# Down projection turned, feed-forward tile stationary, final norm by token rows, ones-matmuls ahead of the first tile and first weight tiles in halves

## The chip, the cores and the metric

The kernel runs on the 8 cores of one Trainium2 chip. No core talks to another: each computes 256 of the 2048 output tokens, and for them it recomputes the keys and values of everything that comes before. The metric is the device time of the slowest core in microseconds, as the median of three runs.

## The reference

One block of a streaming encoder on 2064 frames (16 meta frames and 2048 tokens) with 1024 channels, all in float32. An attention with a forget gate (8 heads of 64) and four trailing-mean pools feed an output projection. A convolution-gated MLP of width 2688 follows, and a last RMSNorm:

```python
z = rmsnorm(h, norm1_g) @ w_in                 # q, k, v, f_logit, u
a = forgetting_attention(q, k, v, f_logit)     # softmax(q.k/8 + F[t] - F[s]), s <= t
p = multiscale_pool(u, w_pool, pool_scale)     # windows 2, 4, 8, 16
h = h + concat([a, p]) @ w_out
up = causal_dwconv(rmsnorm(h, norm2_g) @ w_up, conv_w, conv_b)      # 3 taps
gate, val = up[..., :2688], up[..., 2688:]
h = h + (silu(gate) * val) @ w_down
y = rmsnorm(h, normf_g)
return y[:, 16:]
```

## The kernel before, in words

**Layout.** Activations lie with channels on the 128 partitions and tokens along the free side: `h2` is 128 x 8 channel tiles x 260 tokens (two sets of 128 own tokens, with 2 halo tokens ahead of each for the convolution). Every float32 product is made of three fp32r products (`PASSES`: hi x hi, hi x lo, lo x hi). So each operand exists as a pair: ScalarE writes the `hi` part (`split_hi`), VectorE or GpSimd subtracts it from the source to get `lo` (`split_lo`). Some products (sums with a matrix of ones, the weighting of the values, transposes through an identity) take plain float32 operands; TensorE runs each such product as two instructions.

**Order of the work.** The kernel is written by engine: five blocks (`sync`, `gpsimd`, `scalar`, `vector`, `tensor`) hold each engine's instructions in the order in which it runs them, and semaphores join them. Nothing reorders them, so an instruction that waits holds up all that stands behind it in its own block. The stages are:

1. Projections of the own tokens (`project`, L1385): four query tiles `q0..q3`, then four pool tiles `u0..u3`, each 24 products of 260 or 292 columns. The first weight tiles and the first input half are what TensorE waits for at the start. `squares`, `add_squares` (two adds that halve 8 channel tiles to 4 and then 2) and `stats` (L1399: a product with ones for each of the 2 tiles left) give the norm's sums. `factors` (L981) makes mean, root and reciprocal.
2. Values of all frames in 8 blocks (`values`, L1411), each followed by `stats` of a block to come; then keys in 5 column blocks (`keys`, `last_keys`) of 416 or 400 columns.
3. Attention, head by head (loop at L1606). For each of 17 key tiles `n` TensorE makes two score products (`scores`, L1523), the product that weighs the values of tile n-3 (`weigh`, L1540), and, at places given by `MAX_HALVES` (L158), the products from which VectorE takes the maxima of the next head (`maxima`, L1480). `turn` and `spread` at n = 12 and 14 transpose and broadcast these maxima. ScalarE makes the exponentials (`exps`, L739) and, between them, the `hi` part of later heads' keys (`key_hi`, L728), whose first chunk for head h+2 stands behind the last exponential of head h (L843). In the last head the sums are inverted and spread (`reciprocals`, `spread_sums`, at the `n` of `INV_AT`, L163), and the attention output is normalised and split (`cat_split`, `cat_lows`).
4. Output projection (`mix`, L1559), residual and second norm.
5. MLP in 21 steps of the hidden width (`MLP`, L75 to 78): `gate`, `value` and the `down` tile of two steps before. `up_tile` is 24 products of 260 columns. `down_tile` (L1655) is 24 products of 256 columns: the weights are the stationary operand, 128 output channels at a time, and the hidden tile `hid` moves past them. The sums stay in five banks (`y_ps`) over all 21 steps.
6. End (L1347 to L1372 on VectorE, L930 to L944 on ScalarE, L634 on GpSimd, L1684 to L1702 on TensorE, L523 on the DMA queue): VectorE adds the residual to each part of the sums, ScalarE squares, GpSimd adds pairs of channel tiles, TensorE sums over channels by 1-column products with ones, ScalarE takes the root, VectorE the reciprocal, which is laid on a diagonal and spread over the partitions by another product; VectorE multiplies, and four stores leave.

The few lines of the turned product, as they stand before:

```python
for m in range(KT):                       # 8 tiles of output channels
    part = y_sums(m, m + 1)               # 128 channels x 256 tokens
    for y, (a, b) in enumerate(PASSES):
        mm = nc.tensor.matmul(part, w.part(a)[:, m * P:(m + 1) * P], hid[j % 2].part(b)[:, :], ...)
```

Of the kernel before, what the change touches and what calls it, by code (L numbers as in the profile page):

```python
# [64 lines left out]
for _name, _n in (("g1", KT), ("g2", KT), ("gf", KT), ("p_scale", GROUPS), ("inv_halo", GROUPS * SETS),  # L65
# [44 lines left out]
def raw_uses(i):  # L110
    return sum(raw_slot(j) == raw_slot(i) for j in range(i + 1))
# [7 lines left out]
def lo_count(i):  # L119

    return sum(lo_on_vector(j) == lo_on_vector(i) for j in range(i + 1))
# [36 lines left out]
MAX_HALVES = [[x for x in range(NS) if 1 + x * 20 // NS == half] for half in range(2 * NS)]  # L158
# [4 lines left out]
INV_AT = [1, 2, 4]  # L163
# [5 lines left out]
CAT_ORDER = [0, 1, 2, 4, 5, 6, 7, 3]  # L169
Y_PARTS = [(0, 2), (2, 4), (4, 6), (6, 7), (7, 8)]  # L170
Y_ORDER = [0, 2, 3, 1]
# [13 lines left out]
EARLY_ITEMS = 5  # L185

# [12 lines left out]
def tile_sets(ap):  # L199

    return ap.rearrange("p k (s c) -> p k s c", s=SETS)

# [9 lines left out]
def encoder_block(nc, i_, out):  # L212
    with ExitStack() as ctx:
# [17 lines left out]
        root_tok = sb("root_tok", [P, 2])  # L231
# [9 lines left out]
        def region(size, *layouts):  # L241
# [53 lines left out]
        sqf = cat32[:, :, 0:OWN]  # L295

        (x_raw, x_sq), (Q1, Q2), (x_own, hid) = region(
# [3 lines left out]
            lambda at: (sb("x_own", [P, KT, QN], F32, at), [pair(f"hid{s}", [P, OWN], at) for s in range(2)]))  # L301
# [9 lines left out]
        map_ps, out_ps, up_ps, y_ps = bank[4:6], bank[0:3], [bank[2], bank[0], bank[1]], bank[3:8]  # L311
        root_ps, factor_ps = bank[0], bank[1]


        small_landed, own_landed = sem("small_landed"), sem("own_landed")
        xo_landed, x_landed = ([sem(f"{n}{half}") for half in range(2)] for n in ("xo_landed", "x_landed"))
# [29 lines left out]
        dn_done, y_done, y_added, sqf_done, sqf_added, statf_done = (sem(n) for n in (  # L346
            "dn_done", "y_done", "y_added", "sqf_done", "sqf_added", "statf_done"))
        rootf, rstdf, diagf_done, spreadf_done, y_gained, y_gained_late, y_normed = (sem(n) for n in (
            "rootf", "rstdf", "diagf_done", "spreadf_done", "y_gained", "y_gained_late", "y_normed"))
        y_stored = [sem(f"y_stored{m}") for m in range(KT // 2)]  # L350
# [14 lines left out]

        def lo_sem(i):
            return (w_lo_dve if lo_on_vector(i) else w_lo_pool), lo_count(i)
# [53 lines left out]
        def own(k0, k1):  # L421

            return tile_sets(h2[:, k0:k1, :])[:, :, :, HALO:SN]
# [1361 lines left out]
```

## Time and profile before

| | us |
|---|---|
| median of 3 runs | 567.0 |
| the three runs | 566.96, 567.0, 582.27 |
| the profiled execution, its own time | 566.67 |
| its span on the slowest core (core 7) | 564.9 |
| spans of the eight cores | 562.9 to 564.9 |
| TensorE busy with products | 541.3 |
| VectorE busy | 403.9 |
| ScalarE busy | 310.6 |
| GpSimd busy | 82.9 |

The profile is that of core 7. Times are counted from the first instruction; the execution's own time is 1.8 us longer than the span. A product's record is longer than its share of the engine, because products overlap: the distance from one start to the next (below: the pitch) is what counts. L-numbers are lines of the kernel before. PEld is TensorE's loading of the stationary operand.

### The profile page before, as it was taken

The numbers are of one execution on the slowest core, as the hardware profiler recorded it, in microseconds if no ns is written. First come the engines' busy times: TensorE is split into PE (matmuls) and PEld (weight loads), VectorE is DVE, ScalarE is ACT, GpSimd is POOL, SyncE is SP. The second block draws the span as 40 slices with busy tenths as digits, with TensorE's granted clock in tenths as the row PEclk, the third lists the DMA queues.
The fourth block names the chain that finished last, engine by engine and source line by source line (L and its number), as shares of the span: only waits on it lengthen the run. The fifth ranks groups of instructions, "written<-read, shape, count | busy, mean of one in ns | idle before, by whom it ended". The sixth has DMA issues, their size and how long they took to land.

```text
span 564.9 us, 10691 instructions; the slowest of 8 cores (562.9 to 564.9 us)
## 1 busy us (share of the span) xinstructions
PE 541.3 (96%) x4092; PEld 527.7 (93%) x4092; DVE 403.9 (71%) x750; ACT 310.6 (55%) x604; POOL 82.9 (15%) x65
## 2 busy tenths in 40 slices
PE   1999999999999999999999999999999999999994
PEld 1999999999999999988888889999999999999993
DVE  4797566776376545466666665879999999889845
ACT  6665567773766232077878767673445444443533
POOL 1000000001695001054445230000000000000001
PEclk9999999999999999999999999999999999999996
DMA  8943234241253420311321162746677676555302
GB/s 228 333 173 80 87 98 143 82 136 25 83 151 93 119 74 4 91 39 39 93 59 39 39 185 84 202 129 199 193 210 208 205 201 203 187 171 181 99 2 74
DMA packets 29490, 71.17 MB, mean 126 GB/s; under 512 B 2560, under 2 KB 17024, under 8 KB 28800
## 3 DMA queue, kind: packets, MB, share of 16 engines
q1 hardware_dynamic: 29440, 70.49, 43.0%
q8 instruction: 33, 0.54, 0.4%
q14 instruction: 17, 0.14, 0.1%
HBM read 65.20 MB, written 1.05 MB: 117 GB/s over the span
## 4 chain that ended last, share of the span: by engine, by line
PE 93%; DVE 2%; DMA 1%; ACT 1%; issue 1%; POOL 0%; POOLq 0%; SPq 0%; DVEq 0%
PE bank L1380 45%; PE bank L1426 17%; PE bank L1664 10%; PE bank L1546 8%; PE bank L1493 3%; PE bank L1537 3%; PE bank L1536 2%; DMA raw<-in_w_q 1%; PE bank L1408 1%; PE bank L1510 1%; PE bank L1477 1%; ACT K L736 1%; PE bank L1503 0%; DVE first_lo L952 0%; DVE sums L1063 0%
## 5 line engine op out<-in xcount | busy, mean ns | idle before, releaser
L745 ACT ACTIVATE prob<-bank,gate 128x260 f32<-128x260 f32 (+3 forms) x136 | 56.3, 424 | 40.3 <-PE bank L1537 19.0
L1426 PE MATMUL bank<-WV_hi,xT_hi 128*128 128x260 f32 x272 | 78.2, 288 | 0.0
L1426 PE MATMUL bank<-WV_hi,xT_lo 128*128 128x260 f32 x272 | 77.0, 283 | 0.0
L1426 PE MATMUL bank<-WV_lo,xT_hi 128*128 128x260 f32 x272 | 76.7, 282 | 0.0
L1546 PE MATMUL bank<-prob,V 128*65 128x260 f32 (+3 forms) x272 | 68.3, 334 | 0.0
L1380 PE MATMUL bank<-xk_hi,WK_hi 128*128 128x416 f32 (+1 forms) x160 | 56.6, 354 | 0.0
L1380 PE MATMUL bank<-xk_lo,WK_hi 128*128 128x416 f32 (+1 forms) x160 | 55.6, 347 | 0.0
L1380 PE MATMUL bank<-xk_hi,WK_lo 128*128 128x416 f32 (+1 forms) x160 | 55.5, 347 | 0.0
L1426 PEld LDWEIGHTS bank<-WV_hi,xT_hi 128*128 128x128 f32 x272 | 51.2, 188 | 0.2
L1426 PEld LDWEIGHTS bank<-WV_lo,xT_hi 128*128 128x128 f32 x272 | 51.1, 188 | 0.2
L1426 PEld LDWEIGHTS bank<-WV_hi,xT_lo 128*128 128x128 f32 x272 | 51.2, 188 | 0.0
L1493 PE MATMUL bank<-Q,K 128*128 128x260 f32 (+3 forms) x136 | 45.0, 334 | 1.7 <-ACT K L736 1.7
L1536 PE MATMUL bank<-Q,K 128*128 128x260 f32 (+3 forms) x136 | 46.0, 338 | 0.0
L700 ACT ACTIVATE xk_hi<-raw,small 128x416 fp32r<-128x416 f32 (+1 forms) x40 | 24.9, 639 | 34.0 <-PE bank L1380 23.4
L1285 DVE SCALAR_TENSOR_TENSOR cv<-up,small,cv 128x256 f32<-128x256 f32 x84 | 40.6, 485 | 2.9
L968 DVE SCALAR_TENSOR_TENSOR xk_lo<-raw,small,xk_hi 128x416 fp32r<-128x416 f32 (+1 forms) x40 | 27.6, 718 | 17.7 <-ACT xk_hi L700 17.5
L1380 PE MATMUL bank<-xg_hi,slot_a_hi 128*128 128x260 f32 x136 | 38.8, 285 | 0.0
L1380 PE MATMUL bank<-xg_lo,slot_a_hi 128*128 128x260 f32 x136 | 38.5, 283 | 0.0
L1380 PE MATMUL bank<-xg_hi,slot_a_lo 128*128 128x260 f32 x136 | 38.3, 282 | 0.0
L1537 PE MATMUL bank<-Q,K 128*128 128x260 f32 (+3 forms) x136 | 37.9, 279 | 0.0
L573 POOL TENSOR_TENSOR K<-K 64x2064 fp32r<-64x2064 f32 x7 | 32.3, 4617 | 31.9 <-ACT K L736 31.8
L924 ACT ACTIVATE hid_hi<-cv 128x256 fp32r<-128x256 f32 x21 | 8.8, 419 | 50.0 <-DVE cv L1296 50.0
(249 smaller groups left out, 1710.1 us busy)
## 6 DMA issues: line engine op xcount, KB each, us to landing
raw_late<-in_w_gate SPq DMA_DIRECT2D x21, 512.0 KB, 3.3
raw_late<-in_w_value SPq DMA_DIRECT2D x21, 512.0 KB, 4.4
raw_late<-in_w_down SPq DMA_DIRECT2D x21, 512.0 KB, 3.8
x_raw<-in_xb SPq DMA_DIRECT2D x14, 512.0 KB, 5.1
raw<-in_xk SPq DMA_DIRECT2D x32, 208.0 KB, 2.9
K<-K SPq DMA_DIRECT2D x8, 516.0 KB, 4.2
raw_late<-in_w_out SPq DMA_DIRECT2D x5, 512.0 KB, 8.0
raw_first<-in_w_u SPq DMA_DIRECT2D x4, 512.0 KB, 15.8
```

What stands on the lines that cost most here:

```text
L573: nc.gpsimd.tensor_tensor(K1[h % 2][rows, :], K32[rows, h // 2, :], K2[h % 2][rows, :].bitcast(F32), ALU.subtract).then_inc(klo_done, 1)
L700: nc.scalar.activation(to.hi[:, 0:n], key_raw(x), ACT.Copy, scale=const("g1", k)).then_inc(xkhi_done, 1)
L745: nc.scalar.activation(prob[s % PROBS][:, c0:QN], score_ps[s % 3][:, c0:QN], ACT.Exp, scale=SCALE, bias=gate[:, n, h:h + 1]).then_inc(exp_ ...
L968: nc.vector.scalar_tensor_tensor(to.lo[:, 0:n], key_raw(x), const("g1", k), to.hi[:, 0:n].bitcast(F32), ALU.mult, ALU.subtract).then_inc(x ...
L1285: nc.vector.scalar_tensor_tensor(sets(to[:, :]), sets(up[w][:, :])[:, :, tap:SET + tap], t[tap], sets(to[:, :]), ALU.mult, ALU.add).then_i ...
L1380: mm = nc.tensor.matmul(dst, w.part(a)[:, w0 + k * P:w0 + (k + 1) * P], moving(b, k), start=first and x == 0 and y == 0, stop=last and x = ...
L1426: mm = nc.tensor.matmul(v_ps[v % 4][:, 0:VH], x.part(a)[:, k, cols], WV.part(c)[:, w0:w0 + VH], start=k == 0 and y == 0, stop=k == KT - 1 ...
L1493: mm = nc.tensor.matmul(ps[:, c0:QN], K2[h % 2][:, k0:k0 + P], Q2[:, h, c0:QN], start=True, stop=True)
L1536: nc.tensor.matmul(ps[:, c0:QN], K2[h % 2][:, k0:k0 + P], Q2[:, h, c0:QN], start=True, stop=False)
L1537: mm = nc.tensor.matmul(ps[:, c0:QN], K1[h % 2][:, k0:k0 + P], Q1[:, h, c0:QN], start=False, stop=True)
L1546: nc.tensor.matmul(o_ps[h % 2][0:VD, c0:QN], V32[:, n, h, :], prob[s % PROBS][:, c0:QN], start=n == 0, stop=True, skip_group_check=True).t ...
L1664: mm = nc.tensor.matmul(part, w.part(a)[:, m * P:(m + 1) * P], hid[j % 2].part(b)[:, :], start=j == 0 and y == 0 and (m % 2 == 0 or m == K ...
```

## The change

- **Down projection.** `hid` becomes the stationary operand, 128 tokens of one set at a time, and 512 columns of the weights move: 12 products of 512 columns a tile in place of 24 of 256. The sums now have tokens on the partitions and lie in four banks, one for each set and half of the channels (`Y_BANKS`).
- **Residual.** VectorE's adds at the end go. In their place TensorE puts `h2` into the four banks ahead of the first down tile: 16 plain float32 products of 128 columns with the identity.
- **Final norm.** With tokens on the partitions, ScalarE squares a bank and sums it along its row in one instruction; root and reciprocal are of one column; the gains come as rows (`gf_rows`, a new 512 KB input, loaded behind `x_own`). The sum over channels by products, the diagonal, its spreading and GpSimd's adds go. Stores are rows of 512 values.
- **Start.** 19 products of ones by ones stand ahead of all others on TensorE. `q0` and `q1` are loaded and split in halves of 512 columns; only the 8 gain columns of `small` are loaded ahead of them, the rest later. The split of `u1` moves ahead of the first norm's factors on ScalarE and VectorE, and `stats(1)` behind `u3`.
- **Sums of squares.** For the parts from the third on, a third add leaves one tile, and `stats` has one product with ones in place of two.
- **Attention.** `key_hi(h + 2, 0)` stands ahead of the last exponential of head h; `MAX_HALVES` starts half a place later. In the last head the third spreading of the sums moves from n = 4 to 7, the reciprocals of the second group from n = 0 to 2, and the order in which the concatenated tiles are split changes with it.

The diff, cut to what the text speaks of:

```diff
-MAX_HALVES = [[x for x in range(NS) if 1 + x * 20 // NS == half] for half in range(2 * NS)]
+MAX_HALVES = [[x for x in range(NS) if 2 + x * 20 // NS == half] for half in range(2 * NS)]
-INV_AT = [1, 2, 4]
+INV_AT = [1, 2, 7]
-CAT_ORDER = [0, 1, 2, 4, 5, 6, 7, 3]
+CAT_ORDER = [0, 1, 4, 2, 5, 6, 7, 3]
+HALF = D // 2
+Y_BANKS = [(t, c) for t in range(SETS) for c in range(2)]
+Y_ORDER = [1, 0, 2, 3]
+HALVED = 2
+WARM = 19
+def adds(part):
+    return 2 if part < 2 else 3
...
+            sp.dma_start(small[:, gains], i_["small"][:, gains]).then_inc(gains_landed, 16)
             load_own(0)
-            sp.dma_start(small[:, :], i_["small"]).then_inc(small_landed, 16)
-            load_weights(AT["q", 0])
+            load_first(0, 0)
             load_own(1)
-            for i in range(AT["q", 1], AT["u", 2]):
+            load_first(0, 1)
+            for half in range(2):
+                load_first(1, half)
+            sp.dma_start(small[:, gains.stop:], i_["small"][:, gains.stop:]).then_inc(small_landed, 16)
+            for i in range(HALVED, AT["u", 2]):
                 load_weights(i)
...
             sp.dma_start(x_own[:, :, :], i_["x_own"]).then_inc(own_landed, 16)
+            sp.dma_start(gf_rows[:, :], i_["gf_rows"]).then_inc(gf_landed, 16)
...
                 for n in range(NS):
+                    if h + 2 < HEADS and n == NS - 1:
+                        key_hi(h + 2, 0)
                     exps(h, n)
                     if 1 <= h < HEADS - 1 and n < CHUNKS - 1:
                         key_hi(h + 1, n + 1)
-                    if h + 2 < HEADS and n == NS - 1:
-                        key_hi(h + 2, 0)
...
+            def square(b):
+                act.wait_ge(y_done, b + 1)
+                if b:
+                    act.wait_ge(squared_done, b)
+                nc.scalar.activation(squared, y_ps[b][:, :], ACT.Square, accum_out=y_sums[:, b:b + 1]) \
+                    .then_inc(squared_done, 1)
+            def scaled(b):
+                t, c = Y_BANKS[b]
+                act.wait_ge(y_gained, b)
+                act.wait_ge(rstdf, t + 1)
+                nc.scalar.activation(y_out[b], y_out[b], ACT.Copy, scale=root_tok[:, t:t + 1]).then_inc(y_normed[b], 1)
+            square(0)
+            square(1)
+            square(2)
+            root(0)
+            square(3)
+            root(1)
+            scaled(1)
+            scaled(2)
...
-                    if (h, n) == (HEADS - 1, 0):
+                    if (h, n) == (HEADS - 1, 2):
                         reciprocals(1, 0, RECIPS)
...
+            dve.wait_ge(gf_landed, 16)
+            add_sums(0)
+            gains(1)
+            gains(2)
+            token_factor(0)
+            add_sums(1)
+            normed_rows(0)
+            token_factor(1)
+            normed_rows(3)
...
-                for k in range(2):
-                    mm = nc.tensor.matmul(stat_ps[:, 0:n], ones[:, :], xq[:, k, 0:n], start=k == 0, stop=k == 1)
+                left = KT >> adds(part)
+                for k in range(left):
+                    mm = nc.tensor.matmul(stat_ps[:, 0:n], ones[:, :], xq[:, k, 0:n], start=k == 0, stop=k == left - 1)
...
+            pe.wait_ge(ones_set, 1)
+            for _ in range(WARM):
+                nc.tensor.matmul(turn_ps[:, 0:P], ones[:, :], ones[:, :], start=True, stop=True)
...
-                for m in range(KT):
-                    part = y_sums(m, m + 1)
+                for n, (t, c) in enumerate(Y_BANKS):
                     for y, (a, b) in enumerate(PASSES):
-                        mm = nc.tensor.matmul(part, w.part(a)[:, m * P:(m + 1) * P], hid[j % 2].part(b)[:, :],
+                        mm = nc.tensor.matmul(y_ps[n][:, :], hid[j % 2].part(a)[:, t * SET:(t + 1) * SET],
+                                              w.part(b)[:, c * HALF:(c + 1) * HALF], start=False,
+                                              stop=j == FT - 1 and y == 2, skip_group_check=True)
...
+            def residual():
+                for n, (t, c) in enumerate(Y_BANKS):
+                    for x in range(HALF // P):
+                        nc.tensor.matmul(y_ps[n][:, x * P:(x + 1) * P],
+                                         h2[:, c * (HALF // P) + x, t * SN + HALO:(t + 1) * SN], ident[:, :],
+                                         start=x == 0, stop=False, skip_group_check=True)
```

How instructions move. TensorE at the first down tile before (`slot_b` holds its weights, `xg` is the normed input of the up tiles, operands are written moving, stationary):

```order
L1380 MATMUL bank<-xg_hi,slot_d_lo 128x260
L1664 MATMUL bank<-hid_hi,slot_b_hi 128x256
L1664 MATMUL bank<-hid_lo,slot_b_hi 128x256
L1664 MATMUL bank<-hid_hi,slot_b_lo 128x256
L1664 MATMUL bank<-hid_hi,slot_b_hi 128x256
```

The same place now:

```order
L1443 MATMUL bank<-xg_hi,slot_d_lo 128x260
L1746 MATMUL bank<-ident,h 128x128 x16
L1734 MATMUL bank<-slot_b_hi,hid_hi 128x512
L1734 MATMUL bank<-slot_b_lo,hid_hi 128x512
L1734 MATMUL bank<-slot_b_hi,hid_lo 128x512
```

The weights have become the moving operand with twice the columns, and 16 products with the identity stand ahead of them, once. ScalarE where the first head ends (`prob` are the exponentials, `K` the keys), before:

```order
L745 ACTIVATE prob<-bank,gate 128x130 [waits pv_done,score_done] x7
L745 ACTIVATE prob<-bank,gate 128x128 [waits pv_done,score_done]
L736 ACTIVATE K<-K 64x416 [waits score_done]
L745 ACTIVATE prob<-bank,gate 128x260 [waits pv_done,score_done]
L736 ACTIVATE K<-K 64x416
```

and now:

```order
L772 ACTIVATE prob<-bank,gate 128x130 [waits pv_done,score_done] x7
L763 ACTIVATE K<-K 64x416 [waits score_done]
L772 ACTIVATE prob<-bank,gate 128x128 [waits pv_done,score_done]
L772 ACTIVATE prob<-bank,gate 128x260 [waits pv_done,score_done]
L763 ACTIVATE K<-K 64x416
```

The first chunk of the keys of the head after next has passed the head's last exponential. VectorE from the sums of squares of the own tokens to the third pool tile (`first_lo` are the `lo` parts of weight tiles, `q` the queries), before:

```order
L978 TENSOR_TENSOR xo_sq<-xo_sq 128x584
L952 TENSOR_TENSOR first_lo<-raw_first,first_hi 128x1024 x2
L986 TENSOR_SCALAR rstd_own<-bank 128x292
L988 RECIPROCAL rstd_own<-rstd_own 128x292
L1009 TENSOR_TENSOR q<-bank,rstd_own 128x260
L960 SCALAR_TENSOR_TENSOR xT_lo<-x_raw,small,xT_hi 128x272 x4
L1009 TENSOR_TENSOR q<-bank,rstd_own 128x260
L952 TENSOR_TENSOR first_lo<-raw_first,first_hi 128x1024
L960 SCALAR_TENSOR_TENSOR xT_lo<-x_raw,small,xT_hi 128x272 x4
L1009 TENSOR_TENSOR q<-bank,rstd_own 128x260
L952 TENSOR_TENSOR first_lo<-raw_first,first_hi 128x1024
```

and now:

```order
L1026 TENSOR_TENSOR xo_sq<-xo_sq 128x584
L1000 TENSOR_TENSOR first_lo<-raw_first,first_hi 128x1024 x3
L1034 TENSOR_SCALAR rstd_own<-bank 128x292
L1036 RECIPROCAL rstd_own<-rstd_own 128x292
L1057 TENSOR_TENSOR q<-bank,rstd_own 128x260
L1008 SCALAR_TENSOR_TENSOR xT_lo<-x_raw,small,xT_hi 128x272 x4
L1057 TENSOR_TENSOR q<-bank,rstd_own 128x260
L1008 SCALAR_TENSOR_TENSOR xT_lo<-x_raw,small,xT_hi 128x272 x4
L1057 TENSOR_TENSOR q<-bank,rstd_own 128x260
L1000 TENSOR_TENSOR first_lo<-raw_first,first_hi 128x1024
```

The split of `u1` (the fourth `first_lo` row group before) has moved ahead of the two instructions that write `rstd_own`.

## Rows read from the trace of the kernel before

**Rows 1.** The page, parts 1 and 4: busy time by engine, share of the chain.

```profile
PE 541.3 (96%) x4092; PEld 527.7 (93%) x4092; DVE 403.9 (71%) x750; ACT 310.6 (55%) x604; POOL 82.9 (15%) x65
PE 93%; DVE 2%; DMA 1%; ACT 1%; issue 1%; POOL 0%; POOLq 0%; SPq 0%; DVEq 0%
```

**Rows 2.** Chain that ended last: start us, us, what; MLP steps and the end.

```profile
527.31 2.82 PE bank L1664 x24
...
535.91 2.88 PE bank L1664 x24
```

**Rows 3.** The same chain: blocks of values, products with ones, keys, short float32 products.

```profile
60.16 11.48 PE bank L1426 x96
71.64 0.86 PE bank L1408 x4
145.90 17.92 PE bank L1380 x96
331.35 0.71 PE bank L1510 x6
```

**Rows 4.** A stretch of the MLP: us, busy us of each engine (instructions), clock, DMA share, GB/s.

```profile
380.00:420.00 40.00, 40.00 (x336) 40.00 (x335) 38.41 (x66) 16.84 (x24) 0.00 (x0) 1.00 0.65 194
```

**Rows 5.** Timeline of the start: start us, us, engine, line, what [idle before <- releaser].

```profile
8.07 1.82 ACT L687 ACTIVATE xo_hi<-xo_raw,small 128x292 fp32r<-128x292 f32 x4 [3.71 <-DMA small<-in_small]
12.56 0.56 PE L1380 MATMUL bank<-xo_hi,first_hi 128*128 128x260 f32 x1 [12.56 <-DVE first_lo L952]
12.91 0.42 PE L1380 MATMUL bank<-xo_lo,first_hi 128*128 128x260 f32 x1
18.12 2.18 DVE L978 TENSOR_TENSOR xo_sq<-xo_sq 128x1168 f32<-128x1168 f32 x2 [0.91 <-ACT xo_sq L676]
24.38 0.46 DVE L986 TENSOR_SCALAR rstd_own<-bank 128x292 f32<-128x292 f32 x1 [1.81 <-PE bank L1408]
30.98 0.40 PE L1380 MATMUL bank<-xo_hi,first_hi 128*128 128x292 f32 x1 [0.52 <-DVE first_lo L952]
32.82 1.22 DVE L952 TENSOR_TENSOR first_lo<-raw_first,first_hi 128x1024 fp32r<-128x1024 f32 x1
41.80 0.28 PE L1426 MATMUL bank<-WV_hi,xT_hi 128*128 128x260 f32 x1
```

**Rows 6.** Who waited in the attention stage (236 to 345 us): us, times, longest.

```profile
PEld bank L1493 <- ACT K L736: 3.1, 6, 0.6
PEld bank L1520 <- DVE sums L1063: 1.2, 1, 1.2
```

**Rows 7.** Timeline where the second head begins.

```profile
265.25 0.37 ACT L745 ACTIVATE prob<-bank,gate 128x128 f32<-128x128 f32 x1 [0.19 <-PE bank L1477]
265.64 0.55 ACT L736 ACTIVATE K<-K 64x416 fp32r<-64x416 f32 x1
266.24 0.39 PE L1493 MATMUL bank<-Q,K 128*128 128x260 f32 x1 [0.35 <-ACT K L736]
```

**Rows 8.** Timeline of the end.

```profile
551.64 2.65 ACT L939 ACTIVATE cat<-h 128x512 f32<-128x512 f32 x5 [2.25 <-DVE h L1350]
552.71 0.28 PE L1664 MATMUL bank<-hid_hi,slot_b_lo 128*128 128x256 f32 x1
556.39 0.26 ACT L942 ACTIVATE root_tok<-bank,eps 128x2 f32<-128x2 f32 x1 [1.29 <-PE bank L1687]
556.68 0.17 DVE L1358 RECIPROCAL root_tok<-root_tok 128x2 f32<-128x2 f32 x1 [1.35 <-ACT root_tok L942]
558.62 2.48 DVE L1372 TENSOR_TENSOR h<-h,bank 128x512 f32<-128x512 f32 x4 [1.31 <-PE bank L1701]
559.34 2.34 SPq L525 DMA_DIRECT2D out<-h  x4
```

**Rows 9.** Short stretches of the end, columns as in rows 4.

```profile
555.00:556.00 1.00, 1.00 (x11) 1.00 (x11) 0.33 (x2) 0.10 (x1) 0.00 (x0) 0.96 0.00 0
556.00:557.00 1.00, 0.35 (x2) 0.26 (x2) 0.28 (x2) 0.61 (x3) 0.00 (x0) 0.50 0.00 0
```

More of the change, by code:

```diff
@@ L110, in raw_uses, with hi_count @@
 def raw_uses(i):
-    return sum(raw_slot(j) == raw_slot(i) for j in range(i + 1))
+    return sum(raw_slot(j) == raw_slot(i) for j in range(HALVED, i + 1))
+def hi_count(i):
+    return i + 1 - HALVED
 def lo_on_vector(i):
@@ L119, in lo_count @@
 def lo_count(i):
-    return sum(lo_on_vector(j) == lo_on_vector(i) for j in range(i + 1))
+    return sum(lo_on_vector(j) == lo_on_vector(i) for j in range(HALVED, i + 1))
 def step_splits(j):
@@ L201, in tile_sets, with adds_through @@
     return ap.rearrange("p k (s c) -> p k s c", s=SETS)
+def adds(part):
+    return 2 if part < 2 else 3
+def adds_through(part):
+    return sum(adds(x) for x in range(part + 1))
 class Pair:
@@ L294, in encoder_block @@
         run = [run_first, run_second]
-        sqf = cat32[:, :, 0:OWN]
-        (x_raw, x_sq), (Q1, Q2), (x_own, hid) = region(
+        squared = h2[:, :, :].rearrange("p k c -> p (k c)")[:, 0:HALF]
+        y_flat = cat32[:, :, :].rearrange("p k c -> p (k c)")
+        y_out = [y_flat[:, b * HALF:(b + 1) * HALF] for b in range(len(Y_BANKS))]
+        (x_raw, x_sq), (Q1, Q2), (x_own, hid, gf_rows) = region(
             2 * KT * (META + 2 * P) * 4,
@@ L300, in encoder_block @@
             lambda at: (sb("Q1", [P, HEADS, QN], F32R, at), sb("Q2", [P, HEADS, QN], F32R, at)),
-            lambda at: (sb("x_own", [P, KT, QN], F32, at), [pair(f"hid{s}", [P, OWN], at) for s in range(2)]))
+            lambda at: (sb("x_own", [P, KT, QN], F32, at), [pair(f"hid{s}", [P, OWN], at) for s in range(2)],
+                        sb("gf_rows", [P, D], F32, at)))
         top = fe[:, 0, 0:4]
@@ L633, in _ @@
                     after(OUT_EARLY[h])
-            for m in range(KT // 2 - 1):
-                pool.wait_ge(sqf_done, m + 1)
-                nc.gpsimd.tensor_tensor(sqf[:, 2 * m, :], sqf[:, 2 * m, :], sqf[:, 2 * m + 1, :], ALU.add) \
-                    .then_inc(sqf_added, 1)
         @block.scalar
@@ L974, in add_squares @@
                 dve.wait_ge(sq_done, 2 * (part + 1))
-                for step, half in enumerate((4, 2)):
+                for step, half in enumerate((4, 2, 1)[0:adds(part)]):
                     if step:
-                        dve.wait_ge(add_done, 2 * part + 1)
+                        dve.wait_ge(add_done, adds_through(part - 1) + step)
                     nc.vector.tensor_tensor(xq[:, 0:half, 0:n], xq[:, 0:half, 0:n], xq[:, half:2 * half, 0:n],
@@ L1097, in _ @@
             split_lo(AT["u", 0])
+            split_lo(AT["u", 1])
             factors(0)
@@ L1678, in _ @@
             for kind, j in MLP[2:]:
+                if (kind, j) == ("down", 0):
+                    residual()
                 if kind == "down":
```

198 lines of the change are left out of this document (94 added, 104 removed).

## The prediction, made before the changed kernel had run

> **What bounds the kernel now.** I read the page first. TensorE is busy for 541.3 of 564.9 us, and 93% of the chain that ended last is its work [rows 1]. So an edit counts if it shortens TensorE's stream, removes one of its few waits, or shortens what lies before its first or behind its last product. The chain gives the price of each product as its pitch [rows 2, 3]. The timelines of start and end show what runs while TensorE is not the bound [rows 5, 8], and the list of waits shows what holds it in the attention [rows 6]. I add up changes against the profiled execution (566.67 us; the median of the runs is 0.3 more).
>
> **Down tiles.** Per tile 24 products of 256 columns go, which take 2.82 or 2.88 us [rows 2], mean 2.85, a pitch of 119 ns. Twelve of 512 columns come; no row shows one. The streamed columns are the same, 6144; only the cost per product can shrink. For that I have three pitches: 256 columns 119 ns, 260 columns 11.48 us / 96 = 120 ns, 416 columns 17.92 us / 96 = 187 ns [rows 2, 3]. At 2.4 GHz the columns alone need 107, 108 and 173 ns, so each product costs 12 to 14 ns more, whatever its length. 512 columns need 213 ns; with 14 on top they take 227, and a tile 2.72 us. Saved: 0.13 us x 21 tiles = 2.7. The bounds: no gain (12 products at twice 119 ns), and 5.6 us. The latter comes from the ones-product of 256 float32 columns, two instructions of which each streams for 512 cycles: four of them take 0.86 us, 215 ns each [rows 3], so 12 would take 2.58. I take 2.7, since 416 columns in the same number format are the nearest row.
>
> At this place a rule can be weighed. The rows show 119 ns for 256 columns [rows 2]. The Trainium skill, "TensorE: Matmul & The Clock Gate", section "Wait — 56ns, not 53.3ns?", has warm products start N / 2.4 GHz plus about 2.5 ns apart, 109 ns here; the trace does not agree by 10 ns, and by that rule 512 columns would take 216 ns and the down tiles save 5.5 us instead of 2.7. As a mechanism of this kernel that is rival A.
>
> **Residual on TensorE.** Sixteen float32 products of 128 columns, two instructions each, all on the path: TensorE has no idle time in the MLP, 40.00 busy of 40.00 us [rows 4]. Six short float32 instructions that load 128 columns of stationary data (L1510) take 0.71 us, 118 ns each [rows 3]; 32 x 118 ns = 3.8 us added. The bounds are 3.5 (107 ns, a 256-cycle stream with nothing on top) and 4.5. The VectorE adds that go for it lay behind the last product and are counted at the end.
>
> Does VectorE hold TensorE up then? It is busy for 38.41 of 40 us where TensorE already never waits [rows 4]. Its work per step does not change, TensorE's step of 8.65 us shortens by 0.13, and the residual gives it 3.8 us ahead of the first down tile. I count nothing; if the cover is gone, at most the 2.7 is lost.
>
> **Sums of squares.** Seven parts lose one of two ones-products: 0.86 / 2 = 0.43 us each [rows 3], 3.0 us together, all in TensorE's unbroken stream. The third add on VectorE (256 columns, near 0.4 us) comes while a block of values runs for 11.5 us, and VectorE, busy for 71% of the span [rows 1], has room there, so it is hidden. Bounds 2.5 and 3.1.
>
> **Heads.** At six head starts the maxima product waits for the keys' `hi` part; the load of its stationary operand is held 3.1 us in total [rows 6]. One of them in time: the exponential of the last key tile runs 265.25 to 265.62, then the keys until 266.19, then the product at 266.24 [rows 7]. The reordered ScalarE can start the keys when the last score is there, near 265.25, and ends near 265.8; the product is also asked for later, behind the next scores and their weighing. So the wait goes. What is late next: the last exponential moves to about 266.15, and the third score product of the new head needs its bank near 266.4, which fits narrowly. The maxima end half a place later, and `turn` may wait some 0.05 us. I take 2.8 us of the 3.1; bounds 0 and 3.1.
>
> In the last head the load for the second spreading waits 1.2 us for VectorE, which does 1.7 us of reciprocals ahead of the normalisation [rows 6]. They move behind it. A wait of about 0.2 us stays: 1.0 us gained, bounds 0 and 1.2. The third spreading, now at n = 7, waits also for ScalarE's copies of n = 5, which are done by then.
>
> **Start.** The first product starts at 12.56 us. Its pitch is 215 ns up to 16.4 us, the level of 1.2 GHz, and near 120 after that, the level of 2.4 (records of 0.42 us [rows 5] and 0.28 us [rows 8]). The first halves can be split as soon as the gain columns and the first input half are there; ScalarE waited 3.7 us, up to 8.07, for `small` [rows 5]. I expect the first product near 10.2 us. It then runs out after 12 products: the second halves need the second input half and end near 13.5.
>
> But this is not what sets the end of the stage. Later TensorE waits for VectorE's `u1` (0.52 us), and in the same stretch VectorE waits 1.81 us for TensorE's sums [rows 5]. With `u1` split in that gap VectorE never waits: its adds start at 18.1, as the third query tile's landing sets them; three splits of 1.15 follow, to about 23.6; then factors, queries and the two input splits as before, so that `u2` is split near 32.1, against 34.04 now [rows 5]. TensorE takes `u2` there, then two tiles of 3.35 us and the ones-products (1.0), and the values start at 39.8, against 41.8 now [rows 5]: 2.0 us. If the clock is low when the first tiles run, TensorE reaches `u2` at 32.8 in place of 32.1 and 0.7 of it is lost. I take 1.9; bounds 0.5 (the halves' smaller transfers land later and push the adds) and 2.5.
>
> The 19 warming products are 38 instructions, 8 us at the low level and less once the clock rises; they end between 6 and 9 us, under the loads, and cost nothing. What they give is doubtful. At the end the dense stream stops at 553.0 us and the granted clock goes from 2.4 to 1.2 GHz between 555 and 556 [rows 9]: three idle or thin microseconds are enough here. Between the warming and the first product lie one to four. The Trainium skill says the same of idle gaps ("TensorE: Matmul & The Clock Gate", section "HAM oscillation — how this bites in real kernels"); by this rule the warming gives nothing, and because the stage is set by VectorE my sum hardly changes.
>
> **End.** The last product ends at 553.0 us (552.71 + 0.28), the span at 564.9: 11.9 us [rows 8]. The new path from the last product, which I call 0: ScalarE is still at the third bank's square and the first root (to 0.3; a 512-wide operation takes near 0.65), fourth square to 1.0, add to 1.2, VectorE's scaled bank to 2.0, reciprocal to 2.2, last bank to 2.95; ScalarE's two banks at 2.3 and 2.9. (Small ones are priced at 0.17 and 0.26, a 512-wide VectorE operation at 0.7, rows 8.) The first store is issued at 2.3, before at 559.34. There the span ends 5.6 us after the first issue and 3.8 us after the last multiplication at 561.10 [rows 8]; by the first this gives 7.8, by the second 6.8. I take 7.4, so 4.5 us saved; bounds 3.5 (the row sum in the square costs extra) and 5.5 (the longer rows store faster). The `gf_rows` load of 512 KB is issued when only `x_own` is on the queue, 4 us ahead of the next weight load: hidden.
>
> **Sum.** -2.7 + 3.8 - 3.0 - 2.8 - 1.0 - 1.9 - 4.5 = -12.1. 566.67 - 12.1 = 554.6, and with 0.3 for the median 554.9.
>
> **Rivals.**
> A. Long streams hide the cost per product, as the float32 products of 512 cycles do. For: their 215 ns [rows 3]. Against: 416 columns of fp32r still pay 14 ns. The down tiles save 5.6 in place of 2.7: 552.0.
> B. The freed waits are replaced. The exponentials or VectorE's maxima, half a place later, hold the heads as long as the keys did (2.8 lost), and the start is set by later landings (1.4 lost), with the last head's wait kept (1.0). For: in each case the next releaser is 0.1 to 0.3 us behind. Against: ScalarE and VectorE have room. 554.9 + 5.2 = 560.1.
> C. The turned product doesn't gain, 238 ns, because the load of `hid` and the moving of weights meet the splits that read and write the same slots. 557.6.
> D. Slower than before: the 512-column product streams two cycles a column, as the plain float32 one does, because the weights as moving operand are read at half rate. That is 427 + 14 ns, 214 more than 227, for 252 products: +54 us, 609. It decides from 275 ns a product on (12.1 / 252 = 48 ns more). Against: all fp32r products here stream one column a cycle, whichever operand is activations (the values have weights moving).
>
> **How the numbers follow.** Forecast 0.50, A 0.20, B 0.17, C 0.10, D 0.03. The predicted time is 554.9. The range is 551.0 to 560.0: A with a fast end below, B above. A measurement tells about 2% from no change; 2% under 567.0 is 555.7. The forecast, whose own sum moves by 1.5 us or so, lies below it in two cases of three (0.34), A nearly always (0.19), C in a fifth (0.02): faster 0.55. Slower is D, 0.03. Within 2%: 0.42.
>
> **What would show it.** Right: a pitch of 225 to 230 ns for L1734; 16 identity products in 3.8 us; 0.43 us for each ones-product group from the third part on; no wait of maxima products for keys; values starting near 39.8; 7.4 us from the last product to the end of the span. Wrong: gaps in TensorE's stream in the MLP, new waits for exponentials at the head starts, a pitch near 216 or above 240, or a first product that is not earlier than 12 us.

## The result and the profile after

The changed kernel takes 559.0 us (median of 4 runs, 558.6 to 559.6) against 567.0 (least 566.96), a ratio of 0.986 with a 95% interval of 0.984 to 0.988: 8 us faster, less than the 2% that count here as a difference. The prediction said 554.9, with a range of 551.0 to 560.0. The profiled execution took 559.18 us, its slowest core (2) spans 557.5. Executions in which the cores of one die showed a lower granted clock and took some per cent longer are left out of every time of the kernel after and of the experiments.

These are parts 1 and 4 of the page after, to be read beside [rows 1]: TensorE is busy 2.0 us longer, and its share of the chain went from 93 to 95%.

```profile
PE 543.3 (97%) x3874; PEld 520.1 (93%) x3874; DVE 403.6 (72%) x752; ACT 309.5 (56%) x608; POOL 80.1 (14%) x62
...
PE 95%; DMA 2%; DVE 1%; ACT 1%; SPq 0%; issue 0%; DVEq 0%; ACTq 0%
```

The chain that ended last, core 2 (start us, us, what), answers to [rows 2, 3]:

```profile
41.82 17.32 PE bank L1493 x144
59.14 0.43 PE bank L1475 x2
...
142.72 17.93 PE bank L1443 x96
...
246.70 0.69 PE bank L1577 x6
259.80 0.69 PE bank L1577 x6
273.17 0.69 PE bank L1577 x6
...
326.09 0.69 PE bank L1577 x6
...
341.62 5.27 PE bank L1443 x42
...
383.26 3.57 PE bank L1746 x32
386.83 2.81 PE bank L1734 x12
...
395.41 2.80 PE bank L1734 x12
```

From one such chain to the other the stages can be subtracted (the chain of before is that of its slowest core, 7, as in [rows 3]). Three more lines of the chain of before, where the heads, the last head and the down tiles begin:

```profile
249.98 0.69 PE bank L1510 x6
...
347.68 5.30 PE bank L1380 x42
...
389.35 2.82 PE bank L1664 x24
```

Between the stages of this table both chains agree within 0.1 us.

| term | forecast | measured | from |
|---|---|---|---|
| start of the values | -1.9 | -0.1 | 41.96 to 41.82 |
| sums of squares | -3.0 | -3.0 | values to keys 103.94 to 100.90 |
| heads | -2.8 | -2.1 | 81.37 to 79.39 for six, the first -0.1 |
| last head | -1.0 | -0.8 | 16.33 to 15.53 |
| residual | +3.8 | +3.6 | 32 instructions in 3.57 |
| down tiles | -2.7 | -0.7 | first down tile to last product, 163.64 to 162.90 |
| end | -4.5 | -4.1 | 11.9 to 7.8 |
| sum | -12.1 | -7.4 | spans 564.9 to 557.5 |

The entries are rounded, the sum is that of the spans. Three terms carry most of the miss: the down tiles (2.0), the start (1.8) and the heads (0.7). A down tile is now twelve products at 233 ns; 227 were expected. Before it took 2.84 us on the mean of the chain, now 2.80.

**Start.** Timeline of core 2, the slowest:

```profile
7.51 1.82 ACT L714 ACTIVATE xo_hi<-xo_raw,small 128x292 fp32r<-128x292 f32 x4 [3.15 <-DMA xo_raw<-in_xq]
...
10.86 0.36 PE L1443 MATMUL bank<-xo_hi,first_hi 128*128 128x260 f32 x1 [3.37 <-DVE first_lo L1141]
...
14.79 0.59 PE L1443 MATMUL bank<-xo_hi,first_hi 128*128 128x260 f32 x1 [1.79 <-DVE first_lo L1141]
...
18.49 2.17 DVE L1026 TENSOR_TENSOR xo_sq<-xo_sq 128x1168 f32<-128x1168 f32 x2 [0.83 <-ACT xo_sq L703]
...
25.11 0.46 DVE L1034 TENSOR_SCALAR rstd_own<-bank 128x292 f32<-128x292 f32 x1 [1.04 <-PE bank L1475]
```

Three lines of the timeline of core 6, the fastest:

```profile
10.10 0.36 PE L1443 MATMUL bank<-xo_hi,first_hi 128*128 128x260 f32 x1 [2.16 <-DVE first_lo L1141]
13.48 0.39 PE L1443 MATMUL bank<-xo_hi,first_hi 128*128 128x260 f32 x1 [1.67 <-DVE first_lo L1141]
38.45 0.48 PE L1493 MATMUL bank<-WV_hi,xT_hi 128*128 128x260 f32 x1
```

And TensorE alone by windows, on core 2 first (us, busy, granted clock, DMA share, GB/s), then on core 6:

```profile
12.00:14.00 2.00, 0.99 (x5) 0.50 1.00 367
14.00:16.00 2.00, 1.21 (x5) 0.50 1.05 311
16.00:18.00 2.00, 2.00 (x12) 0.50 1.00 330
18.00:20.00 2.00, 2.00 (x15) 0.82 0.98 288
```

```profile
12.00:14.00 2.00, 0.52 (x4) 1.00 1.05 377
14.00:16.00 2.00, 2.00 (x18) 1.00 0.96 287
```

Both cores were warmed and both had two gaps. On core 6 (2.2 and 1.7 us) the clock stayed at 2.4 GHz; on core 2 it fell to 1.2 at 11.8 us, one microsecond after the end of the longer first gap (3.4 us), and its products ran at 215 ns up to 18.6 us. The stage must be read over all cores: values start at 39.0, 41.9, 41.5, 41.1, 39.8, 40.4, 38.5 and 41.4 us on cores 0 to 7 (mean 40.4), before at 40.6, 39.8, 41.0, 40.5, 41.3, 39.3, 40.6 and 41.8 (mean 40.6). These are first records, and the first one is 0.48 us long where the product now follows a float32 one, 0.28 before. Read from the second product of the values, both means are 40.7: nothing is gained. (The table goes by the chain, in which the values of core 2 begin at 41.82, where the ones-product's record ends.)

**Heads.** Who waited in the attention, to be read beside [rows 6]: of the 3.1 us, 0.7 are left, on three heads. The wait of 1.2 us for the second spreading is gone; 0.3 us stand in its place, for which the profile names no releaser (the prediction had about 0.2).

```profile
PEld bank L1560 <- ACT K L763: 0.7, 3, 0.2
PEld bank L1590 <- issue: 0.3, 1, 0.3
PEld bank L1606 <- DVE K L1069: 0.2, 1, 0.2
```

**End.** Timeline, to be read beside [rows 8]. The last product ends at 549.73 (549.33 + 0.40), the first store is issued 2.1 us later, and the span ends 5.7 us after that.

```profile
549.33 0.40 PE L1734 MATMUL bank<-slot_b_hi,hid_lo 128*128 128x512 f32 x1
...
550.00 0.60 ACT L971 ACTIVATE h<-bank 128x512 f32<-128x512 f32 x1
550.49 0.19 ACT L971 ACTIVATION_READ_ACCUMULATOR h<-bank 128x1 f32 x1
...
551.64 0.75 DVE L1423 SCALAR_TENSOR_TENSOR cat<-bank,root_tok,gf_rows 128x512 f32<-128x512 f32 x1
551.84 1.82 SPq L556 DMA_DIRECT2D out<-cat  x4
```

### The profile page after: what moved, and what is told of

It reads as the page before. It is cut to its first block, busy times and chain, and to the rows that moved or that the text cites. A ratio compares the mean times of both kernels' runs of the same rounds, so it can differ in the third digit from the quotient of the medians.

```text
span 557.5 us, 10269 instructions; the slowest of 8 cores (553.8 to 557.5 us)
## 1 busy us (share of the span) xinstructions
PE 543.3 (97%) x3874; PEld 520.1 (93%) x3874; DVE 403.6 (72%) x752; ACT 309.5 (56%) x608; POOL 80.1 (14%) x62
## 4 chain that ended last, share of the span: by engine, by line
PE 95%; DMA 2%; DVE 1%; ACT 1%; SPq 0%; issue 0%; DVEq 0%; ACTq 0%
PE bank L1443 47%; PE bank L1493 18%; PE bank L1734 10%; PE bank L1616 8%; PE bank L1607 3%; PE bank L1560 3%; PE bank L1606 3%; DMA xo_raw<-in_xq 2%; PE bank L1577 1%; PE bank L1475 1%; PE bank L1544 1%; PE bank L1746 1%; PE bank L1570 1%; PE bank L1590 0%; DVE xo_lo L1008 0%; ACT h L971 0%
## 5 line engine op out<-in xcount | busy, mean ns | idle before, releaser
L1343 DVE SCALAR_TENSOR_TENSOR cv<-up,small,cv 128x256 f32<-128x256 f32 x84 | 40.6, 485 | 2.9
L1443 PE MATMUL bank<-xg_lo,slot_a_hi 128*128 128x260 f32 x136 | 38.5, 283 | 0.0
```

The source lines that it names most:

```text
L1343: nc.vector.scalar_tensor_tensor(sets(to[:, :]), sets(up[w][:, :])[:, :, tap:SET + tap], t[tap], sets(to[:, :]), ALU.mult, ALU.add).then_i ...
L1443: mm = nc.tensor.matmul(dst, w.part(a)[:, w0 + k * P:w0 + (k + 1) * P], moving(b, k), start=first and x == 0 and y == 0, stop=last and x = ...
```

## The experiments

All are edits of the changed kernel. Times are medians, where several runs were made; intervals are of the ratio to the kernel before.

### Start: warming, loads, clock

**e1, no warming.**

```diff
-WARM = 19
+WARM = 0
```

> The changed kernel without the 19 ones-matmuls ahead of the first tile (WARM = 0). In the changed kernel the granted clock stayed at 2.4 GHz on cores 0, 4 and 6, whose values start at 39.0, 39.8 and 38.5 us, and fell to 1.2 GHz in the gap before or behind the first half of the first tile on the others, whose values start at 40.4 to 41.9. Theory 1 (TensorE's clock sets the stage, the warming helps where no fall follows): without it every core computes its first tiles at a pitch near 215 ns, so no core starts its values before 40.4; they start between 40.5 and 42 everywhere, the slowest core loses at most 0.5, and the time is 559.0 to 559.5. Rival (my prediction: VectorE sets the stage and the warming gives nothing): values start as early as before on each core, 38.5 to 39.8 where they did, and the time does not move.

Measured: 559.6 us (ratio 0.9866, interval 0.985 to 0.988). Values start at 39.7 to 42.5, mean 41.0, 0.6 later than with warming; but 0.4 of that is a later landing (VectorE's adds start at 18.9 in place of 18.5 on the mean). From the adds to the values it is 22.1 against 21.9: the warming is worth 0.2 us on the mean, and three cores (39.7 to 40.1) were earlier than Theory 1 allowed. The rival does not hold as it stands either: cores 0, 4 and 6 start at 40.1, 41.1 and 40.0, later than with warming, on cores 0 and 6 only because the adds are later, on core 4 with 0.9 us more from the adds to the values. It is the nearer one for the stage; on the time the intervals overlap.

**e2, the gaps bridged.**

```diff
-WARM = 19
+WARM = 32
+FILL = 7
 ...
 for k in range(KT):
+    if u == 0 and k == HALVES[1][0]:
+        for _ in range(FILL):
+            nc.tensor.matmul(turn_ps[:, 0:P], ones[:, :], ones[:, :], start=True, stop=True)
```

> The changed kernel with 32 ones-matmuls ahead of the first tile instead of 19, and 7 more between the first and the second half of the first tile, so that no gap of over about 0.7 us is left on TensorE up to the second tile. Theory 1 (the clock's fall in these gaps costs the slowest core 1.9 us: 18 to 20 products at 215 in place of 120 ns): the granted clock is 1.0 from 8 us on in every core, the values start at 38.5 to 40 on all, and the time is 557.0 to 557.6. Rival (VectorE or the loads set the stage): the clock holds, but TensorE waits longer for u1 or u2 instead and values start no earlier than 41 on the slowest core; the time stays at 559.0.

Measured: 559.0 us (interval 0.984 to 0.987): no gain. The clock held on all eight cores, though gaps of 1.1 to 1.3 us were left on cores 1, 4 and 6, and every core now starts its values 21.3 us behind VectorE's adds (mean 40.0). But the adds wait for the third query tile's weights, and on core 1 these were split from 17.43 us: adds at 20.66, values at 41.99, the latest of all. The clock was one cause of two.

**e5, the input ahead of the gains.**

```diff
+load_own(0)
 sp.dma_start(small[:, gains], i_["small"][:, gains]).then_inc(gains_landed, 16)
-load_own(0)
 load_first(0, 0)
```

> The changed kernel with two issues of SyncE exchanged at the start: the first half of the input goes first again, and the 4 KB of gain columns behind it. In the kernel before, ScalarE starts the split of that half at 6.25 us on the average of the eight cores, though it waits for the whole 123 KB of small; in the changed kernel at 7.42, and the third query tile's weights are split from 15.3 in place of 14.1. Theory 1 (the row-wise 32-byte pieces of the gain columns hold the queues ahead of the input): the first split starts at 6.3 to 6.8, the third query tile at 14.1 to 14.6, the values 0.7 to 1.2 earlier than in the changed kernel (mean 40.4), the time is 558.0 to 558.6. Rival (the later landing comes from the halved weight transfers or from chance): 7.3 or later for the first split, the time stays at 559.0.

Measured: 559.1 us (interval 0.983 to 0.988). The first split starts at 5.8 on the mean, 1.6 us earlier: 4 KB of 32-byte pieces ahead of the input did hold it up. But the third query tile comes only 0.4 earlier (14.9), and on core 4 the earlier first product only left a longer gap (2.8 us) behind it: values at 41.5.

**e9, both.** Edits of e2 and e5, with WARM = 28 and FILL = 10.

> The changed kernel with both repairs of the start: the input's first half ahead of the gain columns, 28 ones-matmuls ahead of the first tile and 10 between its halves. Theory (two things set the values' start, the later of them wins: TensorE's clock and VectorE's chain from the landing of the third query tile, which runs 21.3 us from the adds to the values where the clock holds): the granted clock stays at 1.0, every core starts its values 21.3 us behind its adds, 39.1 to 40.3, mean 39.5 where the changed kernel has 40.4 and its slowest core 41.9; the time is 557.6 to 558.4. Rival (the slowest core is set by the stores at the end, whatever the start): values earlier, time at 559.0.

Measured: 559.1, 559.2 and 560.9 us (interval 0.985 to 0.990), not faster. VectorE of core 0:

```profile
17.09 1.23 DVE L1001 TENSOR_TENSOR first_lo<-raw_first,first_hi 128x1024 fp32r<-128x1024 f32 x1 [2.52 <-ACT first_hi L690]
19.15 2.17 DVE L1027 TENSOR_TENSOR xo_sq<-xo_sq 128x1168 f32<-128x1168 f32 x2 [0.84 <-ACT xo_sq L704]
```

Values start at 40.51, 21.36 us behind these adds, and within 0.1 of that on all eight cores: the theory of the chain holds. Its input fails: the third query tile was split from 14.8 to 16.4 us, no earlier than in the changed kernel. The slowest core's values came 0.9 us sooner, the end did not: from the last multiplication to the end of the span the eight cores took 5.2 us on the mean, 4.6 in the changed kernel, 4.1 in the one before. That the stores of cores which finish together hold each other up was not tested, and the runs do not bear it out clearly: the last products of the eight cores end within 1.6 us of each other in e9, within 3.1 in e2, and e2 has 5.1 us as well.

### Attention

**e3, the key copy last again.**

```diff
-if h + 2 < HEADS and n == NS - 1:
-    key_hi(h + 2, 0)
 exps(h, n)
 ...
+if h + 2 < HEADS and n == NS - 1:
+    key_hi(h + 2, 0)
```

> The changed kernel with one part of the attention undone: ScalarE makes the first key chunk's hi part behind the last exponential of a head again, as in the kernel before; the maxima stay half a place later. The heads take 13.23 us each on average in the changed kernel (spreading to spreading, 79.39 us for six) and 13.57 before. If the later maxima alone removed the wait: 79.4, no change. If ScalarE's order did it: up to 81.4, with waits of the maxima products for the keys of up to 3 us in the list of waits. My guess is in between, near 80.5, since the product is asked for 0.6 us later, about what the wait was.

**e4, the maxima half a place earlier again.**

```diff
-MAX_HALVES = [[x for x in range(NS) if 2 + x * 20 // NS == half] for half in range(2 * NS)]
+MAX_HALVES = [[x for x in range(NS) if 1 + x * 20 // NS == half] for half in range(2 * NS)]
```

> The changed kernel with the other part of the attention undone: the maxima stand half a place earlier, as before; ScalarE keeps the new order. If ScalarE's order alone removed the wait: six heads in 79.4 us, as now. If the place of the maxima did it: up to 81.4. ScalarE's keys now end 0.1 to 0.2 us before the product is asked for at the new place, which is some 0.6 us behind the old one; so at the old place a wait of 0.3 to 0.5 us per head comes back: 81 us.

**e11, half a place later** (3 + x * 20 // NS).

> The changed kernel with the maxima one more half place later (3 instead of 2). In three of six heads the maxima product of the second key chunk still waits 0.2 us for ScalarE's hi part, and these heads take 13.37 us against 13.10 for the other three (79.39 together). Theory (that wait is the whole difference): all six take 13.10, 78.6 us. Rival (the run of maxima then ends late, and the turn waits for VectorE instead): 79.4 or more, with waits of the turn for run_first or run_second in the list.

Six heads take 80.55 us in e3, as guessed, and 80.13 in e4, where 81 were expected, against 79.39 with both parts and 81.37 with neither: each does some of it, the order of ScalarE more. The first line of TensorE's waits on core 2, in e3, then in e4:

```profile
PEld bank L1560 <- ACT K L763: 1.5, 6, 0.3
```

```profile
PEld bank L1560 <- ACT K L763: 1.8, 9, 0.2
```

e11 takes 81.81, and its profiled execution 562.7 us. The waits for the keys are gone, and these are there instead:

```profile
PEld bank L1570 <- DVE run_second L1089: 1.6, 4, 0.4
PEld bank L1606 <- ACT prob L772: 1.6, 6, 0.3
PEld bank L1570 <- DVE run_first L1089: 1.2, 3, 0.4
```

The rival was right, more so than it said: the turn waits for the run of maxima in seven heads, and the scores for exponentials. The place that the change chose lies between the two waits.

### Down tiles and residual

**e8, 512 columns as two times 256.**

```diff
+for x in range(2):
     for y, (a, b) in enumerate(PASSES):
-        ... y_ps[n][:, :] ... w.part(b)[:, c * HALF:(c + 1) * HALF]
+        ... y_ps[n][:, x * OWN:(x + 1) * OWN] ... w.part(b)[:, c * HALF + x * OWN:c * HALF + (x + 1) * OWN]
```

> The changed kernel with each down product of 512 columns as two of 256 (24 products per tile, as many as before, still turned: the feed-forward tile stationary). Theory 1 (the turn costs and gives nothing, only the number of products counts): a tile takes 2.85 us, as before the change, and the time rises by 1.0 to 560.0. Rival (with the weights moving a product is dearer than with them stationary, which eats part of the gain): 2.95 us or more per tile, 562 or later.

```profile
385.88 2.87 PE bank L1735 x24
...
394.52 2.82 PE bank L1735 x24
```

2.84 us a tile on the mean, as before the change: turning alone costs and gives nothing. The one execution took 559.3 us.

**e7, the moving operand at rest.** The down projection is left out of the result: its moving operand is `dd`.

```diff
-w.part(b)[:, c * HALF:(c + 1) * HALF]
+dd.part(b)[:, :, :].rearrange("p g c -> p (g c)")[:, c * HALF:(c + 1) * HALF]
```

> The changed kernel with the moving operand of the down products read from a tile that nothing writes in the feed-forward part (dd), instead of the down weights; the down projection is left out of the result by that, all waits, sizes and other work are as they were. Twelve products of 512 columns take 2.80 us in the changed kernel, 233 ns each, against 227 that I had worked out from 14 ns on top of the columns. Theory 1 (the extra 6 ns are the splits, which write the next tiles in the same region): 2.72 us per tile. Theory 2 (the cost per product is larger at 512 columns): 2.80 us as now. By the first the down part takes 1.6 us less over 21 tiles.

```profile
385.82 2.78 PE bank L1734 x12
...
394.38 2.77 PE bank L1734 x12
```

2.77 in place of 2.80: reading weights from slots that are being written costs 2 to 3 ns of a product, 231 stay. That is Theory 2, in the main. The splits themselves still ran, and `hid` was written as before, so what they cost otherwise this run does not show.

**e6, the residual as transposes.**

```diff
-start=x == 0, stop=False, skip_group_check=True)
+start=x == 0, stop=False, is_transpose=True, skip_group_check=True)
```

> The changed kernel with the 16 identity products of the residual as transposes (the same operands, passed through), which write the same blocks of the four banks before the first down tile adds to them. A float32 identity product is two instructions of 112 ns here (3.57 us for 32); the three transposes of a head's maxima take 0.37 us, 123 ns each, one instruction. Theory 1 (the residual's cost is the second pass of float32): 16 x 123 = 2.0 us in place of 3.57, the time falls by 1.6, to 557.4 or 557.5. Rival (the load of each 128 columns of stationary data sets the pitch): 3.5 us, 559.0.

```profile
382.81 1.75 PE bank L1746 x16
384.56 2.80 PE bank L1734 x12
```

Sixteen instructions of 109 ns in place of 32 of 112: 1.8 us less on TensorE, and 557.7 us (ratio 0.983, interval 0.981 to 0.985). The residual's cost is the second pass.

### End

**e10, the last two down tiles by token sets.**

```diff
-for kind, j in MLP[2:]:
+for kind, j in MLP[2:-2]:
 ...
+for t in range(SETS):
+    for j in (FT - 2, FT - 1):
+        down_tile(j, [t])
```

`down_tile` skips the banks of the other set; ScalarE takes the first root right behind the second square, and VectorE normalises the first two banks.

> The changed kernel with the last two down tiles in another order: both tiles' products for the first 128 tokens, then both for the other 128, so that the first two banks are complete six products (1.4 us) earlier; the first two banks are then normalised and stored by themselves, and only the other two stand behind the last product. In the changed kernel the first store is issued 2.3 us and the span ends 7.9 us behind the last product; all 1.05 MB go out in one stretch of busy queues. Theory 1 (the end is the first store's issue plus 5.6 us of transfer and landing): with half of the data gone early the last stores are issued 2.2 to 2.6 us behind the last product and land 3.4 us after that; 6.0 us, the time falls by 1.9 to 557.1. Rival (the landing takes as long for half the data): 7.4 or more, the time at 558.6 or later.

```profile
547.97 1.41 DVE L1422 SCALAR_TENSOR_TENSOR cat<-bank,root_tok,gf_rows 128x512 f32<-128x512 f32 x2
548.75 3.56 SPq L556 DMA_DIRECT2D out<-cat  x4
...
550.71 0.75 DVE L1422 SCALAR_TENSOR_TENSOR cat<-bank,root_tok,gf_rows 128x512 f32<-128x512 f32 x1
```

On core 1, whose last product starts at 548.76 and whose span is 555.8: 6.6 us from the end of that product, 7.8 on core 2 of the changed kernel (means of the eight cores: 6.2 and 7.3). The time is 557.8 (ratio 0.9835, interval 0.982 to 0.985). Two thirds of what was expected: the last store still needs over 4 us behind the last multiplication at 551.5.

**e12, e6 and e10 together.**

> The changed kernel with the two edits that paid by themselves: the residual as transposes (e6, 1.3 us) and the last two down tiles by token sets (e10, 1.2 us); the start, the maxima and all else as in the changed kernel. Theory (the two are independent, one takes time from TensorE's stream, the other from what lies behind it): 559.0 - 1.3 - 1.2 = 556.5 us, a ratio of 0.981 to 0.982 to the kernel before. Rival (the stores of eight cores that end closer together hold each other up): 557.2 or more.

Measured: 556.4 us over five runs (555.7 to 558.2), ratio 0.981, interval 0.980 to 0.983. The gains add up, and this version is faster than both kernels; whether it reaches the 2% under the one before stays open, as the interval holds 0.98.

## Why the prediction missed by four microseconds

**Right.** What bounds the kernel; the ones-products (0.43 us each, seven times); the residual (3.6 against 3.8); the order's effect on the last head. The end came 0.4 longer on the slowest core. I had two prices for it: first issue plus 5.6 us, and last multiplication plus 3.8. The first was nearly exact there (5.7 measured), and I took a value between the two. But part of that is which core is the slowest: from the first issue to the end of the span the eight cores took 4.7 to 5.7 us, and from the last product 7.3 on the mean, 12.2 before. The square's row sum costs an instruction of its own, 0.19 us, which the lower bound had named.

**Down tiles: the step that failed** is "each product costs 12 to 14 ns more, whatever its length". 512 columns pay 20 ns. Set over the columns, the four sizes are 0.465 (256), 0.461 (260), 0.449 (416) and 0.456 ns (512) a column, where 2.4 GHz alone gives 0.417 (1 / 2.4): most of what comes on top goes with the columns. At the down tiles, for the same 6144 columns, 24 products take 2.84 us (before and in e8) and 12 take 2.80: by this pair 3 to 4 ns go with a product, and 0.45 ns with a column. That is an estimate for this stage; for 416 columns it gives 190 ns, where the keys show 187. e7 gives the slots that are being written 2 to 3 ns; where the rest comes from is open. Rival C had named that contention, but wanted 238 ns; 233 lies in the middle between it and the forecast. Rival A's 216 is refuted here, and with it what the Trainium skill ("TensorE: Matmul & The Clock Gate", section "Wait — 56ns, not 53.3ns?") would make of the time: the 17 ns between its rule and this trace are more than at 256 columns.

**Start: three steps failed.** The chain itself was right: with `u1` in VectorE's gap, 21.3 us pass from the adds to the values where the clock holds, 23.7 on the slowest core before; 2.3 saved, or 2.1 if the second product of the values is taken in both, where 2.0 were forecast. But I let the adds start at 18.1 as before, "as the third query tile's landing sets them". The landing moved: on the mean of the cores the adds start at 18.5 in place of 17.3. My lower bound had named this, my sum did not hold it. And of the clock I wrote that 0.7 us is lost if it is low. It was low on five cores; the adds-to-values time is 22.6 to 23.1 on cores 1, 2 and 7, where it was low longest, so 1.3 to 1.8 are lost. On the slowest core nothing of the 2 us is left: against the slowest core before, the adds of core 2 start 0.4 us later (18.49, before 18.12), and 1.6 us more go by from there than where the clock held (22.97 in place of 21.34).

That "the warming gives nothing" came out nearly so in the mean (0.2 us, e1), though not for its reason on cores 0, 4 and 6, whose clock stayed up over two gaps. On cores 1, 2, 3 and 5 it fell after a first gap of 3.4 to 4.2 us. The Trainium skill ("TensorE: Matmul & The Clock Gate", section "HAM oscillation — how this bites in real kernels") has TensorE drop to the low clock in a long idle gap, and on these four cores the trace agrees. The length of the gaps alone does not tell it: on core 7 the clock fell with gaps of 2.7 and 2.5 us, and in e5 it fell on core 2 (2.4 and 2.3) and held on core 3 (2.2 and 2.5).

That the repairs (e2, e5, e9) bring nothing to the time shows a third step, which my sum took for granted: that a gain at the start reaches the end of the span. In one profiled execution each, the last product of the eight cores ends 0.3 to 0.4 us earlier on the mean (548.3 to 548.5, 548.7 in the changed kernel), so the gain in the mean goes through TensorE's stream; behind the last multiplication 5.1 to 5.3 us follow in place of 4.6, and it is lost there. Why is open.

**Heads: rival B, in part.** "So the wait goes" held at the first key chunk. At three heads the copy of the second chunk took its place: the freed wait was replaced, as the rival had it, but by the keys again and not by the exponentials or VectorE's maxima that it named. These heads take 13.37 us, the others 13.10, and the list puts 0.7 us on them. ScalarE's timeline says why it is every second head. The start of the instruction behind a copy of keys comes 0.44 to 0.46 us after that copy's start for an even head, and 0.57 for an odd one. With the two exponentials between the copies slower to follow as well (1.33 in place of 1.06 us from the first copy to the second), it makes 1.90 against 1.51 us from the start of the first copy to what follows the second.

```profile
262.93 0.55 ACT L763 ACTIVATE K<-K 64x416 fp32r<-64x416 f32 x1
...
263.50 0.48 ACT L772 ACTIVATE prob<-bank,gate 128x260 f32<-128x260 f32 x1
...
276.03 0.54 ACT L763 ACTIVATE K<-K 64x416 fp32r<-64x416 f32 x1
...
276.48 0.46 ACT L772 ACTIVATE prob<-bank,gate 128x260 f32<-128x260 f32 x1
```

The down tiles were mis-sized toward rival C, the heads and the start toward B. The sum of B, the forecast with its freed waits replaced, was 560.1; 559.0 is nearer to it than to the forecast.

## What to carry to other kernels

A cost on top of the columns can be read as one per instruction or as one per column. Three lengths (256, 260 and 416 columns) fitted both readings within 2 ns a product or 0.016 ns a column, and at 512 columns they part: 227 against 230 to 238 ns. Price the longer instruction by both before one is chosen; here it was nearly all a cost per column, and halving the products gave less than a third of what was expected. A stage at the start of a program on many cores has several releasers (landing, clock, VectorE), and they fall differently on each core. So add up what the slowest can lose, not what the profiled one would gain, and do not count on a gain there until the end of the span shows it. Behind the last product look for output that can be finished and sent ahead of it (e10); and a float32 product with the identity that only places data can be a transpose at half the price (e6).

## What the runs showed of the hardware

- A transpose of 128 float32 columns took 109 ns, the identity product of the same block 223 (two instructions); the following products added to what the transposes wrote (e6).
- fp32r products started 0.449 to 0.465 ns a column apart at 256 to 512 columns; turning the operands alone changed nothing (e8).
- An activation on 64 partitions let the next one start after 0.44 to 0.46 us for even heads and after 0.57 for odd ones, whose rows are the upper 64 partitions. Whether the partitions are the cause was not tested.
- The clock held over the 2.2 and 1.7 us gaps of core 6 and fell after the 3.4 us gap of core 2; with gaps of 2.2 to 2.7 us it did either, on different cores (e5: cores 2 and 3). Ahead of the first fall the clock column reads 1.00 even where the pitch is 215 ns (before the change up to 16 us); there the clock has to be read from the pitch.
